# Two transformer blocks on one core: read-out heads in turns, a first tile reordered, sums a block sooner, a table in its own place

## What was changed

It has four parts.

- In `finish`, the read-out's matmuls of the two heads take turns: for each pair of chunks the first product of head 0 and of head 1, then the second of both, then the small ones of both. Before, all of head 0 came ahead of all of head 1.
- The first token half's sums of the norm between the blocks are put after two blocks of the second half, not one. VectorE takes the weighted squares of tiles 0 to 3 in the loop, after the residuals of tiles 6 and 7, not behind the loop.
- In the second gate-and-up, both hand-written orders of the first tiles take tile 0's gate ahead of tile 1's convolution, and ScalarE takes the first copy of tile 3 ahead of the SiLU of tile 0.
- The low-rank table `lw` lies in columns of its own and loads before the window attention is over; TensorE's first low-rank product waits for that load, not for that of `rst64`.

```diff
-    rst64, lw, gg_0 = r8.tile(512), r8.tile(384), r8.tile(512)
+    rst64, gg_0 = r8.tile(512), r8.tile(512)
+    lw = Region(H2 + 8192 + 96).tile(384)
...
                         block(2, m, a)
-                        if m == 0 and a:
+                        if m == 1 and a:
                             fin_sums(0)
...
                 if s == 0:
-                    pe.wait_ge(*table_in.at("rst"))
+                    pe.wait_ge(*const_in.at("lora"))
                     pe.wait_ge(*a_step.at("lora"))
...
                     pe.wait_ge(*v_evac.at(("rk", (s, j))))
-                    R = slice(64 * j, 64 * j + 64)
-                    for n_ in range(4):
+                for n_ in range(4):
+                    oos = [o[HALF[j], n_ * 128:n_ * 128 + 128] for j in range(2)]
+                    for j, oo in enumerate(oos):
                         a0 = j * 512 + n_ * 128
-                        x0 = n_ * 128 + 64 * j
-                        oo = o[R, n_ * 128:n_ * 128 + 128]
                         M.matmul(oo, UW[:, a0 + 64:a0 + 128], Arb[:, a0:a0 + 128], start=True, stop=False)
+                    for j, oo in enumerate(oos):
+                        a0, x0 = j * 512 + n_ * 128, n_ * 128 + 64 * j
                         M.matmul(oo, Vt[:, x0:x0 + 64], Ark[:, a0:a0 + 128], start=False, stop=False)
-                        for c in (2 * n_, 2 * n_ + 1):
-                            if c == 0 and hf == 0:
-                                continue
+                    for c in (2 * n_, 2 * n_ + 1):
+                        if c == 0 and hf == 0:
+                            continue
+                        for R, oo in zip(HALF, oos):
                             ins = M.matmul(oo[:, (c % 2) * 64:(c % 2) * 64 + 64], SS[R, c * 64:c * 64 + 64],
                                            r[R, c * 64:c * 64 + 64], start=False, stop=(c % 2 == 1))
...
# ScalarE, first_tiles of the second gate-and-up
-                    units(11, 4)
+                    units(11, 3)
                     up_taps(0)
-                    units(15)
+                    units(14, 2)
+                    gate_taps(0)
+                    units(16)
                     up_taps(1)
-                    units(16, 2)
-                    gate_taps(0)
+                    first_state(2, 3)
+                    gate_silu(0)
+                    units(17)
+                    gate_taps(1)
                     units(18, 2)
-                    gate_taps(1)
-                    gate_silu(0)
-                    first_state(2, 3)
+                    third_state(2, 2)
+                    second_state(2, 3)
                     units(20)
-                    third_state(2, 2)
                     gate_silu(1)
-                    units(21)
-                    second_state(2, 3)
-                    units(22, 2)
+                    units(21, 3)
                     up_taps(2)
                     units(24)
...
# VectorE, the same
-                    units(11, 4)
+                    units(11, 3)
                     up_conv(0)
-                    units(15)
+                    units(14, 2)
+                    raised("c12", 2, 0)
+                    gate_conv(0)
+                    units(16)
                     up_conv(1)
-                    units(16)
-                    raised("c12", 2, 0)
+                    raised("c12", 2, 1)
+                    raised("c11", 2, 3)
                     units(17)
-                    gate_conv(0)
-                    units(18)
-                    raised("c12", 2, 1)
-                    units(19)
                     gate_conv(1)
-                    raised("c11", 2, 3)
-                    units(20)
+                    units(18, 2)
                     raised("c22", 2, 2)
-                    units(21, 3)
+                    units(20, 4)
                     up_conv(2)
...
# VectorE, down projection of the first block
                         residual(("dn", tag, part, m, a), m, a, gate(m))
+                    if tag == 1 and part == 2 and m > 5:
+                        for k in (2 * m - 12, 2 * m - 11):
+                            weighted(k, 0)
             if tag == 1:
-                for k in range(8):
+                for k in range(4, 8):
                     weighted(k, 0)
...
# GpSimd
+        G.dma_start(lw, D["lora"]).then_inc(*const_in("lora"))
         stage_over(pool, "windows", 0)
-        G.dma_start(lw, D["lora"]).then_inc(*table_in())
         G.dma_start(rst64, D["rst64"][:, 0:512]).then_inc(*table_in("rst"))
```

More of the change, by code:

```diff
@@ L495, in emit @@
     y_f, e1_f, cc_f = [r9.tile(512) for _ in range(3)]
-    assert r9.at <= TAIL
+    assert r9.at <= H2 + 8192 + 96 and H2 + 8192 + 96 + 384 <= TAIL
     r8 = Region(ring_at, ring_at + SLOT * NSLOT)
```

## What the kernel has to compute

```python
def rwkv7_scan(r, w, k, v, a, bvec):                # 6 heads of 64
    def step(state, inp):
        r_t, d_t, k_t, v_t, a_t, b_t = inp
        sa = jnp.einsum('bhvk,bhk->bhv', state, a_t)
        state = (state * d_t[:, :, None, :] + sa[..., None] * b_t[:, :, None, :]
                 + v_t[..., None] * k_t[:, :, None, :])
        return state, jnp.einsum('bhvk,bhk->bhv', state, r_t)

# rwkv7_mixer: the low-rank products
    w = -jax.nn.softplus(-(f32(w0) + jnp.tanh(wd) @ f32(w2))) - 0.5
    a = jax.nn.sigmoid(f32(a0) + ad @ f32(a2))
    g = jax.nn.sigmoid(gd) @ f32(g2)

def conv_ffn(h, w_up, conv_w, conv_b, w_down):      # 1024 -> 2 x 2816 -> 1024
    u = h @ w_up
    s = u.shape[1]
    up_pad = jnp.pad(u, ((0, 0), (CONV_WIDTH - 1, 0), (0, 0)))
    uc = conv_b + sum(conv_w[i] * up_pad[:, i:i + s] for i in range(CONV_WIDTH))
    gate, val = jnp.split(uc, 2, axis=-1)
    return (jax.nn.silu(gate) * val) @ w_down

# between the blocks
    return rms_norm(x, final_norm_g)                # then h = rms_norm_2(x, mix_norm_g)
```

## The kernel as it stood

| | |
|---|---|
| time, median of 3 runs | 3136.37 us |
| the profiled execution: its time, its span | 3138.35 us, 3136.5 us |
| TensorE matmul, busy | 2956.9 us (94%) |
| VectorE, ScalarE, GpSimd, busy | 1725.1, 1234.1, 789.5 us (55, 39, 25%) |
| granted TensorE clock, mean | 0.982 of full speed |
| chain that ended last, by engine | PE 78%, DVE 12%, ACT 4%, POOL 2%, issue 2%, DMA 2% |

### Profiler output for the unedited kernel

One profiled execution on the slowest core, in us unless ns is written; L12 is line 12 of the kernel. 1 busy time (PEld: TensorE's weight loads), 2 busy tenths in 40 slices (PEclk: granted clock), 3 DMA queues, 4 the chain that ended last, 5 costly groups with the idle time before them and its releaser, 6 DMA issues.

```text
span 3136.5 us, 45398 instructions
## 1 busy us (share of the span) xinstructions
PE 2956.9 (94%) x19304; PEld 2284.0 (73%) x19304; DVE 1725.1 (55%) x2409; ACT 1234.1 (39%) x2014; POOL 789.5 (25%) x732
## 2 busy tenths in 40 slices
PE   6999999999999999999989989988888989999999
PEld 2469965555767888888877767766666878888887
DVE  6268824665446744444347353276653877777333
ACT  4235424444323533332226554344433454555211
POOL 1013303443314344342012000021111344545100
PEclk9999999999999999999999989999989999999999
DMA  6012210000041222235122010000021122224412
GB/s 261 34 54 95 81 38 28 15 28 15 28 164 51 88 81 81 85 117 227 46 71 98 27 41 28 7 6 3 2 109 71 47 85 81 81 81 181 154 43 79
DMA packets 48346, 228.20 MB, mean 73 GB/s; under 512 B 6181, under 2 KB 6181, under 8 KB 34704
## 3 DMA queue, kind: packets, MB, share of 16 engines
q1 hardware_dynamic: 22176, 133.18, 12.2%
q0 software_dynamic: 25968, 92.11, 7.6%
HBM read 184.24 MB, written 41.03 MB: 72 GB/s over the span
## 4 chain that ended last, share of the span: by engine, by line
PE 78%; DVE 12%; ACT 4%; POOL 2%; issue 2%; DMA 2%; POOLq 0%; DVEq 0%; ACTq 0%; SPq 0%
PE ps L596 10%; PE ps L982 8%; PE ps L983 8%; PE ps L984 8%; PE ps L606 8%; PE ps L607 8%; PE ps L608 8%; PE ps L745 3%; PE ps L650 2%; PE ps L1273 2%; DVE ar L2302 1%; PE ps L811 1%; DMA ar<-in_xT 1%; PE ps L709 1%; POOL ar L3363 1%
## 5 line engine op out<-in xcount | busy, mean ns | idle before, releaser
L606 PE MATMUL ps<-r,r 128*128 128x512 f32 x1224 | 487.4, 398 | 15.1 <-DVE ar L2627 8.9
L982 PE MATMUL ps<-r,r 128*128 128x512 f32 x1232 | 481.2, 391 | 11.3 <-ACT ar L1823 10.7
L984 PE MATMUL ps<-r,r 128*128 128x512 f32 x1232 | 479.8, 389 | 0.0
L983 PE MATMUL ps<-r,r 128*128 128x512 f32 x1232 | 479.8, 389 | 0.0
L607 PE MATMUL ps<-r,r 128*128 128x512 f32 x1224 | 479.4, 392 | 0.0
L608 PE MATMUL ps<-r,r 128*128 128x512 f32 x1224 | 479.1, 391 | 0.0
L2652 DVE TENSOR_TENSOR r<-ar,r 128x512 fp32r<-128x512 f32 x308 | 321.3, 1055 | 268.5 <-ACT r L1819 246.4
L1496 ACT ACTIVATE ar<-ps 128x256 f32<-128x256 f32 (+3 forms) x330 | 147.0, 470 | 472.5 <-PE ps L709 91.5
L606 PEld LDWEIGHTS ps<-r,r 128*128 128x128 f32 x1224 | 231.8, 189 | 73.9 <-issue 20.3
L982 PEld LDWEIGHTS ps<-r,r 128*128 128x128 f32 x1232 | 231.6, 188 | 61.7 <-issue 12.0
L607 PEld LDWEIGHTS ps<-r,r 128*128 128x128 f32 x1224 | 231.9, 190 | 50.0 <-issue 2.8
(11 more groups left out here) (326 smaller groups left out, 4597.6 us busy)
## 6 DMA issues: line engine op xcount, KB each, us to landing
ar<-in_w_mod SPq DMA_DIRECT2D x24, 1024.0 KB, 5.0
ar<-in_w_gu SPq DMA_DIRECT2D x22, 1024.0 KB, 5.0
acts<-ar POOLq DMA_DIRECT2D x44, 512.0 KB, 3.1
ar<-in_w_up SPq DMA_DIRECT2D x22, 1024.0 KB, 4.9
ar<-in_w_in SPq DMA_DIRECT2D x19, 1024.0 KB, 4.9
ar<-in_w_dn SPq DMA_DIRECT2D x32, 512.0 KB, 3.6
ar<-acts POOLq DMA_DIRECT2D x28, 512.0 KB, 12.2
x<-ar POOLq DMA_DIRECT2D x48, 256.0 KB, 2.3
```

The lines of the kernel that those rows point to most:

```text
L606: M.matmul(o, whk, hi[k][:, a:a + n], start=k == 0, stop=False)
L982: M.matmul(o, hi[:, c], xh[j], start=begins and j == 0, stop=False, skip_group_check=True)
L983: M.matmul(o, hi[:, c], xl[j], start=False, stop=False, skip_group_check=True)
L984: ins = M.matmul(o, lo_[:, c], xh[j], start=False, stop=j == 3, skip_group_check=True)
```

## Measured

Faster: a run takes 1.1% less time than it did.

The kernel after takes 3104.13 us (median of 4 runs, 3101.84 to 3106.77); the kernel before took 3135.8 us in the same comparison. The ratio is 0.9887, with a 95% interval of 0.9873 to 0.9901: 1.1% or some 32 to 35 us faster. The profiled execution took 3106.11 us, with a span of 3104.3 us.

A forecast was written before the change was run, and what follows sets the result against it. TensorE, busy for 94% of the span, was taken to bound the kernel. Read-out 17 us, low-rank table 5, sums 4 and gate-and-up 5 summed to 31 us less: 3106 us predicted, range 3094 to 3119.

The forecast's parts named there:

- The read-out: Read-out matmuls of RWKV's six steps: 2.4 to 4.0 us saved a step, 14 to 24 us in all, counted as 17.
- whether two 64-column products over 128 rows overlap: Read-out's large products: 1.16 us falls to 0.6 us if opposite halves overlap over 128 rows, to 1.0 us if not.
- The small ones of both heads: Read-out's small products of two heads: should fall from 0.74 to about 0.30 us.
- The reason behind that term: Read-out: the next matmul wrote the same 64 columns; after the change neighbours write opposite halves, as in the quads.
- The low-rank table: Low-rank matmul's 5.7 us wait for the second of two loads: its own table loads long before, 5 us saved.
- The step that failed: Low-rank matmul: its other input is ready about when the 5.7 us wait for the load began.
- The sums of the norm between the blocks: First half's sums: one more block covers the wait up to 7.7 us for GpSimd; VectorE's norm limits it, 4 us kept.
- The first tiles of the second gate-and-up: Second gate-and-up's 9.7 us wait for a ScalarE copy: taking it ahead saves 7 us, 5 us net.
- the third copy of tile 3: Second gate-and-up: of the 7 us saved, 2 us may come back as waits for the third copy.

## Looking back

### Why the prediction was right, and where its terms were off

I forecast 3106 us, a sum of 31 us less (3105.4 us to be exact), and 3104.13 us were measured. The main cause is the forecast one, the read-out: of the 3.7 us saved in each of its six turns, 2.6 us come from products of two heads that TensorE now works on side by side, and 1.1 us from fewer changes between 128-row and 64-row products. Put alone into the kernel before, the new order of its matmuls saved 23 us (3114.69 us, ratio 0.9926). The read-out is the row of small matmuls, in each of RWKV's six steps, that turns the states of two heads into output; per head and pair of chunks it has two products over 128 rows and two over 64, and each product shows as two instructions. One read-out of two heads fell from 7.6 to 3.9 us, six of them from 46 to 23 us, and all of them lie in the chain that ended last.

The terms were sized unequally well.

- *The read-out, forecast 17 us out of 14 to 24, was sized too low.* Six times 3.7 us are 22 us, and 23 us were measured. I had hedged on whether two 64-column products over 128 rows overlap; they do fully: four instructions of both heads take the 0.22 us that two of one head took. The small ones of both heads, for one pair of chunks, went from 0.74 to 0.38 us, not to 0.30 us.
- *The reason behind that term was partly wrong.* I put the old cost down to neighbours that write the same 64 columns, and the gain to neighbours that write opposite halves. But with the 128-row products head by head (first and second of head 0, then of head 1), or with the small ones head by head, both heads still took 0.97 us for a pair of chunks, and the kernel 3106.78 and 3106.46 us. What counts is that both heads stand between two changes of kind (128-row to 64-row products and back). Before, all of head 0 came ahead of all of head 1, and no such stretch held both. With as many stretches of one kind as before (16) but both heads in each, a read-out took 5.0 us; with a quarter of them (4) and never both heads in one, it took 5.9 us. So of the 3.7 us saved, 2.6 us are overlap, and 1.1 us are eight changes of kind fewer at 0.14 to 0.15 us each, a term my sum didn't have.
- *The low-rank table, forecast 5 us, was wrong.* With its place, load and wait changed alone the kernel took 3138.6 us, ratio 1.0003 (0.9993 to 1.0012): no gain. The step that failed is that the low-rank product's other input is ready about when the wait for the load began: behind the load stood ScalarE's tanh, a function table load of 1.28 us and a sigmoid of 1.05 us, and the wait only fell from 5.7 to 3.8 us. The trace has 2.7 us won at the next stage and nothing left at the end of RWKV's steps; in between, three stretches of 3.4 us ran at a granted clock of 0.50 or 0.51. They are not shown to come from the table: with only gate-and-up's first tiles changed, so that this stage was the old program, the trace has such stretches too. All ten executions with the table moved had a mean granted clock of 0.979 to 0.981, where 17 of 25 of the kernel before had 0.982 or 0.983; at an equal clock they were some 2 to 5 us shorter, an estimate from few executions. What lowered the clock stays open.
- *The sums of the norm between the blocks, forecast 4 us.* Put one block later, with their inputs made earlier and nothing else changed, they saved 6.6 us (3131.9 us, ratio 0.9979, interval 0.9969 to 0.999). The exchange was as forecast: 7.7 us of waiting for GpSimd gone, 3.8 us back as a wait for VectorE's norm. What I left out is a second wait for GpSimd, of 1.8 us before the second half's sums, which went too, and the clock: after the long wait three f32 sums ran at a granted clock of 0.52 (4.2 us), and without it at 1.00 (2.6 us).
- *The first tiles of the second gate-and-up, forecast 5 us.* Their new order alone saved 3.8 us (3134.24 us, ratio 0.9988, interval 0.9978 to 0.9997). In the whole change the wait of 9.7 us for ScalarE's copy shrank to 2.5 us and one of 1.0 us vanished, but 3.3 us came back seven products later, for the third copy of tile 3: that was foreseen in kind and put at 2 us. And each of the two waits is followed by slow matmuls, where there was one such stretch before.

The timeline of TensorE shows the last point. Before, one gap, after which matmuls start every 0.43 instead of every 0.23 us:

```profile
2528.38 0.77 PE L982 MATMUL ps<-r,r 128*128 128x512 f32 x1 [9.69 <-ACT ar L1823]
2528.94 0.63 PE L983 MATMUL ps<-r,r 128*128 128x512 f32 x1
```

After, two gaps:

```profile
2490.66 0.47 PE L983 MATMUL ps<-r,r 128*128 128x512 f32 x1 [2.53 <-ACT ar L1826]
...
2492.65 0.63 PE L984 MATMUL ps<-r,r 128*128 128x512 f32 x1
2493.08 0.63 PE L985 MATMUL ps<-r,r 128*128 128x512 f32 x1
...
2514.91 0.47 PE L983 MATMUL ps<-r,r 128*128 128x512 f32 x1 [3.30 <-ACT ar L1826]
```

The granted clock tells the same by stretches (stretch in us, its length, TensorE busy with its instructions, granted clock, share of the DMA engines, GB/s), before and after:

```profile
2518.40:2528.30 9.90, 0.29 (x2) 0.64 0.28 106
2528.40:2531.00 2.60, 2.60 (x6) 0.50 0.00 0
```

```profile
2490.70:2495.40 4.70, 4.70 (x14) 0.64 0.00 0
...
2514.90:2519.40 4.50, 4.49 (x13) 0.62 0.00 0
```

0.50 is the lower of the two levels, 1.2 GHz, and 1.00 the higher, 2.4 GHz. Each slow stretch of about eight matmuls costs some 8 x 0.2 = 1.6 us. So 4.9 us less waiting made about 3 us in this trace (from -29.3 to -32.3 us in the comparison of starts).

The four parts alone sum to 0.74 + 0.21 + 0.12 - 0.03 = 1.04% of the time, the whole change to 1.13%; within the intervals they add up. The table's miss of 5 us and the read-out's of 6 us in the other direction cancelled, so it is luck that the total is nearer than its terms.

What bears on it in the Trainium skill: "TensorEngine Tiling (Array Packing)", section "Key Properties", says that different tiles of the array load weights and multiply in parallel, and its section "Available Configurations" counts 128 rows by 64 columns as two tiles; the traces agree, with 0.22 us for four instructions of two heads and for two of one. In the Trainium skill the section "Key Properties" of that page also says that changing the tiling mode drains TensorE; the traces agree in that each change costs time here, 0.14 us. The Trainium skill's page "TensorE: Matmul & The Clock Gate", section "The mechanism", says that matmuls start and end strictly in program order; where the 128-row products went head by head, the trace shows head 1's first product ahead of head 0's second, and the pair no slower than in turns, so here the measurement decides.

### What to carry to other kernels

Where small matmuls use half of TensorE's columns or rows, put those of the other half between the same two changes of row count, in any order: that made 0.97 us do the work of two times 0.95 us. Count the changes between 128-row and 64-row products as well, here at 0.14 us each. Before a wait is priced by its length, look at what ends next behind it: of three waits of 5.7, 7.7 and 9.7 us the first gave nothing in the kernel's time, the second 6.6 and the third 3.8 us. In each case another producer was 2.5 to 4 us behind, and slow stretches of TensorE's clock came, went or moved, by up to 1.6 us each.

### What was not expected of the hardware

- The trace does not show the two heads' products in program order: with first, second, first, second in the program, all four instructions of the first products start first (0.37 us), then those of the second (0.22 us).
- A 128-row product of 64 columns costs 0.11 us an instruction alone (0.22 us for two) and 0.055 us when the other half of the columns works beside it (0.22 us for four).
- After waits of 2.5 and 3.3 us in gate-and-up the granted clock fell for about eight matmuls each. But the length of a wait doesn't settle it: after a wait of 2.5 us in RWKV's steps the same 160 small products ran at full clock in the trace of the kernel before (5.5 us) and partly at 0.50 in that of a kernel whose code is the same up to there (6.57 us). So a slow stretch that is new in a trace need not come from the change.
- Two executions of the same code up to the first difference stood 2.2 us apart at 890 us of the span, which is of the size of the 2.7 us that the table's shorter wait won.
